# Shorter peel of the feed-forward loops, and other places for the copies of the gate row

### What is the reference?

```python
DEPTH, SEQ, D_MODEL, D_FF = 2, 256, 1024, 2816

def swiglu(h, w_gate, w_up, w_down):
    return (jax.nn.silu(h @ w_gate) * (h @ w_up)) @ w_down

def residual_add(x, y, g_post, gate, res_w):
    return x + res_w * (1 + gate) * rms_norm(y, g_post)

def first_block(x, c, ...):
    c_act = jax.nn.silu(c)
    for l in range(DEPTH):
        mod = (c_act @ ada_w[l] + ada_b[l]).reshape(bsz, N_SUB, 3, D_MODEL)[:, :, :, None, :]
        h = modulate(x, norm_pre[l, 0], mod[:, 0, 0], mod[:, 0, 1])
        x = residual_add(x, swiglu(h, ...), norm_post[l, 0], mod[:, 0, 2], 0.5)
        h = modulate(x, norm_pre[l, 1], mod[:, 1, 0], mod[:, 1, 1])
        y = token_mixer(h, ...)                      # ends in merged @ w_out
        x = residual_add(x, y, norm_post[l, 1], mod[:, 1, 2], 1.0)
        h = modulate(x, norm_pre[l, 2], mod[:, 2, 0], mod[:, 2, 1])
        x = residual_add(x, swiglu(h, ...), norm_post[l, 2], mod[:, 2, 2], 0.5)
    return x
# second_block: attention and a mixture of experts, twice
```

### What does the change do?

Blocks written out ahead of the feed-forward loop go from four to two, and the loop makes four turns instead of three, on all three engines. In the fourth dense step (k == 3) VectorE writes out block 3 and the last block besides, since it reloads `c_row` ahead of block 4, and its loop makes three turns there. VectorE's gate copies in a dense step move from block 3, behind the product of gate and up, to block 2, behind the low part of the hidden values. In the output projection VectorE now takes chunk 2's low part behind the gate copies; it stood between the gate factors and the copies.

```diff
 def block_order(nb):
-    peeled = 3 if nb % 2 == 0 else 4
+    peeled = 1 if nb % 2 == 0 else 2
     return peeled, (nb - 1 - peeled) // 2
...
                     lo(n0 + 3 * g - 1, i)
                     add(1)
                     silu(g - 1, i)
-                    if g == 3:
-                        gate_copies(b["u"] + 2)
                     add(2)
                     lo(n0 + 3 * g, i)
                     add(3)
                     lo(n0 + 3 * g + 1, i)
                     add(4)
                     turn_lo(g - 1, i)
+                    if g == 2:
+                        gate_copies(b["u"] + 2)
                     add(5)
...
-                for g in range(1, 1 + peeled):
-                    if k == 3 and g == 4:
-                        dve.wait_ge(c_ready, 2)
-                        own(dve.tensor_copy(c_row[:], z_mix[:, 1, :]))
+                first, pairs = 1 + peeled, turns
+                for g in range(1, first):
                     block_(g)
-                with dve.Fori(0, turns) as i:
-                    block_(1 + peeled, i)
-                    block_(2 + peeled, i)
+                if k == 3:
+                    block_(first)
+                    dve.wait_ge(c_ready, 2)
+                    own(dve.tensor_copy(c_row[:], z_mix[:, 1, :]))
+                    first, pairs = first + 1, turns - 1
+                with dve.Fori(0, pairs) as i:
+                    block_(first, i)
+                    block_(first + 1, i)
+                if k == 3:
+                    block_(nb - 1)
                 silu(nb - 1)
...
                 elif kind == "out":
-                    gate_row(b, step[1], b["u"], between=lambda: lo(b["n"] + 2))
+                    gate_row(b, step[1], b["u"])
+                    lo(b["n"] + 2)
                     lo(b["n"] + 3)
                     ahead(b["n"] + 4)
```

More of the change, by code:

```diff
@@ L275, in build @@
     assert FIRST_UNITS + FFN_UNITS * len(dense_steps) == UNITS and FFN_BLOCKS == FFN_UNITS + 2
-    assert block_order(FFN_BLOCKS)[0] == 4
+    assert block_order(FFN_BLOCKS)[0] == 2
     with ExitStack() as ctx:
```

### Where does the old version spend its time?

How to read it: one execution, slowest core, us unless ns; L and a number is a source line. 1 busy time by engine, 2 the same in 40 slices (tenths; PEclk the granted TensorE clock), 3 DMA queues, 4 the chain that set the end, 5 groups by cost and what they waited for, 6 DMA issues and landing times.

```text
span 2416.9 us, 28388 instructions
## 1 busy us (share of the span) xinstructions
PE 2180.3 (90%) x10492; PEld 1623.7 (67%) x10492; DVE 1457.3 (60%) x2214; ACT 883.6 (37%) x1093; POOL 72.1 (3%) x93
## 2 busy tenths in 40 slices
PE   2999899988998998999979998877999979889998
PEld 2788788866886886888857886655455467644553
DVE  6988677657886987766657986764122157532212
ACT  2343545534343343545534334421211244211111
POOL 0000000000000000000000001100000011000000
PEclk9999999999999999999989999877999989889999
DMA  8997443325995896444336983411999944139997
GB/s 347 379 375 303 148 164 145 137 111 224 361 372 197 323 380 254 149 156 148 131 127 246 363 360 129 143 51 53 354 394 396 407 180 171 48 134 382 385 388 295
DMA packets 86336, 592.64 MB, mean 245 GB/s; under 512 B 9680, under 2 KB 13136, under 8 KB 15568
## 3 DMA queue, kind: packets, MB, share of 16 engines
q1 hardware_dynamic: 79760, 579.90, 61.7%
q10 hardware_dynamic: 6464, 11.19, 1.4%
HBM read 590.00 MB, written 1.05 MB: 245 GB/s over the span
## 4 chain that ended last, share of the span: by engine, by line
PE 82%; DVE 9%; ACT 3%; DMA 2%; issue 2%; POOL 1%; DVEq 0%; SPq 0%; POOLq 0%; ACTq 0%
PE gu L2036 12%; PE tr L2036 11%; PE acc L1765 11%; PE acc L1769 10%; PE acc L1768 10%; PE gu L1765 6%; PE gu L1769 6%; PE gu L1768 6%; PE acc L2036 5%; PE tr L1809 3%; DVE w_lo L991 2%; DMA proj<-ada_stream 1%; DVE proj L1064 1%; DVE x_tok L1683 1%; PE tr L1817 1%
## 5 line engine op out<-in xcount | busy, mean ns | idle before, releaser
L991 DVE TENSOR_TENSOR w_lo<-stage,w_hi 128x2048 fp32r<-128x2048 f32 x240 | 548.0, 2287 | 77.5 <-ACT w_hi L526 77.4
L526 ACT ACTIVATE w_hi<-stage 128x2048 fp32r<-128x2048 f32 x240 | 457.3, 1911 | 296.2 <-PE acc L1769 272.8
L1064 DVE SCALAR_TENSOR_TENSOR proj<-proj,c_row 128x1024 f32<-128x1024 f32 x240 | 291.8, 1219 | 47.4 <-DMA proj<-ada_stream 37.2
L1765 PE MATMUL acc<-w_hi,hT_hi 128*128 128x512 f32 (+1 forms) x736 | 308.0, 418 | 9.1 <-DVE hT_lo L1353 5.1
L1768 PE MATMUL acc<-w_lo,hT_hi 128*128 128x512 f32 (+1 forms) x736 | 291.8, 397 | 0.0
L1769 PE MATMUL acc<-w_hi,hT_lo 128*128 128x512 f32 (+1 forms) x736 | 291.7, 396 | 0.0
L1765 PE MATMUL gu<-w_hi,hT_hi 128*128 128x512 f32 x704 | 279.5, 397 | 13.0 <-DVE pair L1132 8.8
L1769 PE MATMUL gu<-w_hi,hT_lo 128*128 128x512 f32 x704 | 274.8, 390 | 0.0
L1768 PE MATMUL gu<-w_lo,hT_hi 128*128 128x512 f32 x704 | 274.3, 390 | 0.0
L2036 PE MATMUL gu<-stage,got 128*64 128x512 f32 x1024 | 242.9, 607 | 1.6 <-DVE got L1205 1.6
L1765 PE MATMUL acc<-w_hi,yT_hi 128*128 128x512 f32 (+1 forms) x460 | 184.1, 400 | 14.0 <-DVE yT_lo L1565 5.7
(11 more groups left out here) (222 smaller groups left out, 2650.9 us busy)
## 6 DMA issues: line engine op xcount, KB each, us to landing
stage<-wstream SPq DMA_DIRECT2D x432, 1024.0 KB, 6.2
proj<-ada_stream SPq DMA_DIRECT2D x120, 1024.0 KB, 7.5
tf<-bgate_in ACTq DMA_DIRECT2D x12, 256.0 KB, 4.7
proj<-rel_in ACTq DMA_DIRECT2D x16, 192.0 KB, 2.3
proj<-t_in ACTq DMA_DIRECT2D x8, 192.0 KB, 2.4
z_mix<-c_in ACTq DMA_DIRECT2D x2, 512.0 KB, 5.3
x_tok<-x_in ACTq DMA_DIRECT2D x1, 1024.0 KB, 20.1
x_out<-x_tok SPq DMA_DIRECT2D x1, 1024.0 KB, 4.0
```

The lines of the kernel that those rows point to most:

```text
L526: act.activation(w_hi[:, n % PARTS, :], stage[:, n % STAGES, :], ACT.Copy).then_inc(hi_ready, 1)
L991: dve.tensor_tensor(w_lo[:, n % PARTS, :], stage[:, n % STAGES, :], w_hi[:, n % PARTS, :].bitcast(F32), ALU.subtract).then_inc(chunk_ready, 1)
L1064: ins = dve.scalar_tensor_tensor(w, w, 1.0, c_row[:], ALU.mult, ALU.mult, accum_out=dst)
L1765: ins = pe.matmul(dst, l_hi, r_hi, start=start, stop=False, skip_group_check=True)
```

### How fast was the old version?

| | us |
|---|---|
| median of 3 runs | 2418.93 |
| lowest and highest | 2415.74, 2418.93 |
| profiled execution, its time | 2418.93 |
| its span | 2416.9 |
| TensorE matmul busy (10492) | 2180.3 (90%) |
| VectorE busy (2214) | 1457.3 (60%) |
| ScalarE busy (1093) | 883.6 (37%) |

### What did the forecast say?

TensorE was taken to bound the kernel at both places; 6.4 (projections) + 4.8 (dense steps) + 1 (first dense step), about 12 us, on 2418.9 less about 1 for run spread, gave 2430 us, range 2421 to 2436.

### Faster or slower?

The kernel now needs 0.88% more time.

The changed kernel took 2437.95 us against 2417.34 us before, a ratio of 1.0088 with a 95% interval of 1.0070 to 1.0105. A second comparison, on another occasion, gave 2437.98 against 2416.26 us, again 1.0088 (1.0072 to 1.0104). The change makes the kernel about 21 us slower; 12 were forecast.

A forecast was written before the change was run, and what follows sets the result against it.

The forecast's parts named there:

- The output projections, forecast 2 x 3.2 us: Output projection: chunk 2's low part, now behind the copies, starts TensorE at about 536.9, 3.2 us lost, twice: 6.4 us.
- The shorter peel by itself, forecast nothing: Feed-forward blocks: one more loop turn and fewer written-out blocks should move nothing that the trace shows.
- the 17.2 of the stretch that the forecast read for it: Dense step: TensorE busy for the whole 17.2 us of a block, looped or written out; VectorE has about 16.1.
- The dense steps, forecast 3 x 1.6 = 4.8 us: Three dense steps: the product ends near 610.0, TensorE needs it at 608.4; 1.6 us lost each, 4.8 us.
- the forecast, adding up 24 matmuls, had 608.4: Dense step: TensorE ends the down product 24 matmuls of 0.234 us after 602.75, at 608.4, and needs the product there.
- the first dense step (1 was forecast): First dense step: copies of 1.28 us stand ahead of VectorE's chain with the modulation matrix loads; about 1 us, an estimate.
- The way to the other side, shorter code saving issue time: Chain's issue, 2% or 48 us: saving a quarter would cover the new waits, ending about 2415 us; faster 0.06.

### Why was the prediction right in its direction and too small in its size?

**What makes the kernel slower: right.** The prediction said that VectorE would wait for the gate matmuls in front of work that TensorE needs, both in the output projections and in block 3 of the dense steps. That is the main cause: TensorE's waits for them grew by 14 us in the profile. With only the projection's part of the change the kernel took 2421.94 us against 2413.47 (ratio 1.0027), with only the dense steps' gate copies (VectorE's copies of the spread gate row out of the transpose banks) moved ahead 2423.73 us (1.0043), of 1.0088 in all. The Trainium skill, "DVE: scalar operands, raw-bit mode, write accounting and state across instructions", section 5, says that VectorE's queue is one in-order queue; the traces agree, as VectorE stood for 5.01 us with a column, a bias and a low part behind it that needed nothing of the gate matmuls.

**The output projections, forecast 2 x 3.2 us: right.** The low part that now stands behind the copies was forecast to come 3.2 us too late for TensorE, whose wait for it was 3.07 us. With this part alone the mixers grew by 3.3 us each, and the timed difference was 6.5 us by the ratio, with an interval of 3.4 to 9.9. In the two profiles of the whole change the mixers grew by 7.7 and by 3.6 us together, as stretches of halved clock stood in other places than before.

**The shorter peel by itself, forecast nothing: right, but not in company.** With fewer blocks written out and the copies left in block 3 the ratio was 1.0009 (0.9994 to 1.0023), and the loop had no gap on TensorE. A block of the loop takes 16.8 us, not the 17.2 of the stretch that the forecast read for it, but TensorE is busy for all of it as was said. With the copies moved as well VectorE is late, and its entry into the loop at block 3 shows: between the bias and the next column it loses 0.25 us more there than in code written out, and TensorE's wait was 2.05 us where VectorE is in its loop, 1.80 where block 3 is written out (third dense step), and 1.73 with the copies moved and the four written-out blocks kept.

**The dense steps, forecast 3 x 1.6 = 4.8 us: the step that failed.** The prediction put the product of gate and up 1.6 us behind TensorE's need of it, once in each of steps 2 to 4, and nothing else. Steps 2 to 4 grew by 12 us together (4.2, 3.3 and 4.3 in one profile of the changed kernel, 4.1, 3.7 and 4.2 in another). Three things were mis-sized or missing:

- TensorE's stop itself was too small, about 2.3 us in steps 2 and 4 and 2.1 in step 3 in place of 1.6. The mechanism was right: in the second step VectorE's product ended 0.16 us later than forecast (612.77, less the 2.61 us by which this block starts later, against 610.0). But TensorE was ready for it earlier: in the kernel before it started its next half at 608.07, where the forecast, adding up 24 matmuls, had 608.4. And it went on 0.13 us behind the end of the product. In step 3, where the clock did not fall, block 3 took 20.7 us, 18.6 before. (The record of the wait is 0.3 us shorter than what it adds to the block, with a wait of 1.73 us as with one of 0.46.)
- The clock had no term in the forecast, and no room in its range. In the second and fourth step TensorE stood for 2.05 us at a granted clock of 1.00 and then got a mean of 0.61 over the next 4.4 us. Block 3 took 22.5 us there against 20.7 in the third step; 0.25 us of that is the longer wait, so the clock cost about 1.6 us each, 3.2 in all, in two profiles of two. With one column of 1.2 us moved ahead of the copies the wait fell to 0.46 us, block 3 to 19.3 us at the full clock, and the kernel took 6.8 us less.
- In the third step a later wait came on top, 0.68 us in one profile and 1.18 in the other, and blocks 4 and 5 together took 1.2 and 1.5 us more than twice the usual 16.8. VectorE had been standing for a load of the modulation matrix at that point:

```profile
851.85 1.23 DVE L1064 SCALAR_TENSOR_TENSOR proj<-proj,c_row 128x1024 f32<-128x1024 f32 x1 [2.74 <-DMA proj<-ada_stream]
...
856.35 0.68 DVE L1132 TENSOR_TENSOR pair<-pair,gu 128x512 f32<-128x512 f32 x1
```

That this load is the cause is not shown. In the kernel before, VectorE's waits for these loads were 0.4 to 1.0 us in this part of the step; but with the shorter peel alone one of them was 2.13 us and the blocks kept their 16.8 us. With the last column put ahead of the copies they were up to 3.2 us, and TensorE's later waits remained. Why it came only in the third step is open.

The clock's part was seen only with both halves of the change in the dense steps: it fell behind none of the waits of 1.73 us with the copies moved alone. Whether the 0.3 us of longer wait or the place of the wait makes the difference is not shown.

The sum is then near: 6.6 us for the projections as measured alone and 12 for dense steps 2 to 4, with 0.6 to 2.5 for the first dense step (1 was forecast), 19 to 21 us. Of the 2.5 some 1.6 are not the change's: they are a halved clock behind a wait of block 2 that the kernel before has as well, and that brought it with the shorter peel alone too. The first stack as a whole grew by 20.0 and 18.1 us in the two profiles. What the parts sum to when timed alone (1.0027, 1.0043, 1.0009: about 19 us of 21) leaves little for the two acting together, and the intervals of 3 to 4 us to either side don't resolve it.

**The way to the other side, shorter code saving issue time: it didn't come.** Issue kept its 2% of the chain, and the peel alone saved nothing.

### What carries over to other kernels?

Before moving an operation that waits for another engine, count what stands behind it in the same queue up to the next thing that the bottleneck engine needs, and compare with that engine's need: here the gate copies cost nothing (1.0003) with a low part, a column and the product between them and TensorE's need, and 10 us (1.0043) with two columns more between. Put work with no dependence in front of such a wait (one column of 1.2 us gave back 6.8 us). And price a new wait of TensorE with the clock behind it, here 1.6 us, as an addition that may come or not.

### What did the runs show of the hardware?

The halved clock came behind some waits and not behind others; these are the counts over all eight profiles. After 1.72 to 1.80 us of idle time in block 3 it stayed at 1.00 in six of six cases. After 2.05 or 2.06 us in block 3 of steps 2 and 4 it fell in four of four, and after 2.06 us in block 3 of step 1 it stayed in two of two; after 2.26 us there, with the column ahead of the copies, it fell. A wait of 2.2 us in block 2 of step 1, which every kernel here has, brought it in two of eight. After the 3.1 us in a projection it stayed in two of two where only the projection was changed, and fell in three of four in the two profiles of the whole change and in one of two with the column ahead. So a wait's length alone does not settle it in these runs. A stretch at the half level behind block 3's wait was 3.4 us long and cost about 1.6 us.

The Trainium skill, "TensorE: Matmul & The Clock Gate", part 1, calls the number of matmuls at the lower clock at a kernel's start run-variable for one and the same kernel. The traces show the like in the mixers, where two profiles of the changed kernel differ by 4.0 us in the second mixer (307.3 and 303.3), but not for block 3 of steps 2 and 4, which took 22.5 us in both.
